# The down product of a decoder layer, with the weight tiles stationary and all 68 tokens moving

## The edit

The stationary operand of the down product becomes a 128 x 64 half of a 128 x 128 weight block, and the moving one is the tile of `hid` with all 68 tokens. The result stands by feature: each of 8 blocks of 128 output features has 68 columns, four blocks in bank 5 and four in bank 6. `h` is copied by VectorE, turned, into `residual_T` (`hT`); two matmuls with the identity as stationary operand open the two banks with it, and every later matmul accumulates. ScalarE copies the first bank out and stores it on its own queue, VectorE copies the second and the sync engine stores it. The host turns the output into rows.

```diff
+        hT = at_("residual_T", CA, [KT, OW])
-        y_rows, y_rows_s = at_("y_rows", SA + 528, [512]), at_("y_rows_smp", SA + 1040, [256])
+        y_T = at_("y_by_feature", SA + 528, [2, KT // 2 * OW])
 # sync engine, at the end
+            sp.wait_ge(y_ok, 1)
+            sp.dma_start(y[:, 4 * OW:], y_T[:, 1]).then_inc(y_stored, 16)
             sp.wait_ge(win_stored, 16 * 2)
+            sp.wait_ge(y_stored, 16)
 # ScalarE, at the end
-            for i in range(2):
-                act.wait_ge(y_ok, i + 1)
-                act.dma_start(y_p[:, 256 * i:256 * i + 256], y_rows[:, 256 * i:256 * i + 256]).then_inc(stored, 16)
-            act.wait_ge(y_ok, 3)
-            act.dma_start(y_s, y_rows_s).then_inc(stored, 16)
+            act.wait_ge(d_ps, 1)
+            nc.scalar.copy(y_T[:, 0], bank[5][:, 0:4 * OW]).then_inc(ya_ok, 1)
+            act.wait_ge(ya_ok, 1)
+            act.dma_start(y[:, 0:4 * OW], y_T[:, 0]).then_inc(stored, 16)
 # VectorE, after the normed transposes, and at the end
+            for i in range(2):
+                V.tensor_copy(p_tiles(hT, KT)[:, 2 * i:2 * i + 2], p_columns(bank[i][:, 0:256])).then_inc(hT_ok, 1)
+            V.tensor_copy(s_tiles(hT, KT), s_columns(bank[5][:, 0:256], 4)).then_inc(hT_ok, 1)
-            dve.wait_ge(d_ps, 1)
-            for i in range(2):
-                t = slice(256 * i, 256 * i + 256)
-                V.tensor_tensor(y_rows[:, t], bank[5][:, t], h_p[:, t], ALU.add).then_inc(y_ok, 1)
-            dve.wait_ge(du_ps, MF // 2)
-            V.tensor_tensor(y_rows_s, bank[6][:, 0:256], h_s, ALU.add).then_inc(y_ok, 1)
+            dve.wait_ge(d_ps, 2)
+            V.tensor_copy(y_T[:, 1], bank[6][:, 0:4 * OW]).then_inc(y_ok, 1)
 # TensorE
                 if s == 1:
                     pe.wait_ge(hln_ok, 1)
+                    pe.wait_ge(hT_ok, 3)
             pe.wait_ge(hid_ok, 4)
+            for q in range(2):
+                mm(bank[5 + q][:, 0:4 * OW], ident, hT[:, 4 * q:4 * q + 4], start=True, stop=True)
             for p in range(0, MF, 2):
...
                 pe.wait_ge(hidt_ok, 2 + 2 * (p // 8))
-                for t in (p, p + 1):
-                    i = rows_p(bank[5], hid[:, t], wide(n, t % 2), t == 0, t == MF - 1)
-                if p == MF - 2:
-                    i.then_inc(d_ps, 1)
-                for t in (p, p + 1):
-                    i = rows_s(bank[6], hid[:, t], wide(n, t % 2), t == 0, t == MF - 1)
-                i.then_inc(du_ps, 1)
+                for q in range(2):
+                    for t in (p, p + 1):
+                        for m in range(4):
+                            i = narrow(bank[5 + q][:, m * OW:m * OW + OW], wide(n, t % 2)[:, 512 * q + 128 * m:512 * q + 128 * m + 128], hid[:, t],
+                                       start=False, stop=True, skip_group_check=True)
+                    if p == MF - 2 and q == 0:
+                        i.then_inc(d_ps, 1)
+                i.then_inc(du_ps if p < MF - 2 else d_ps, 1)
```

More of the change, by code:

```diff
@@ L78, in program @@
 def program(nc, x, late, win, wo, wx, ff, dn, par, cst1, cst2, csel, cpage, pages, table, dk, dv, sk, sv,
-            y_p, y_s, k_new, v_own, v_smp, lf_own, lf_smp, win_k, win_v):
+            y, k_new, v_own, v_smp, lf_own, lf_smp, win_k, win_v):
     f32, i32, f32r = mybir.dt.float32, mybir.dt.int32, mybir.dt.float32r
@@ L260, in program @@
         f_ps, sg_ok, hid_ok, hidt_ps, hidt_ok = sem("ffn_in_psum"), sem("ffn_sigmoid_ready"), sem("hidden_rows_ready"), sem("hidden_T_in_psum"), sem("hidden_ready")
-        du_ps, d_ps, y_ok = sem("down_block_done"), sem("down_in_psum"), sem("y_ready")
+        hT_ok, du_ps, d_ps, y_ok, ya_ok = sem("residual_T_ready"), sem("down_block_done"), sem("down_in_psum"), sem("y_second_half_ready"), sem("y_first_half_ready")
         dve_st, act_st, pool_st = sem("vector_step"), sem("scalar_step"), sem("pool_step")
-        kv_stored, stored, win_stored = sem("own_keys_and_values_stored"), sem("outputs_stored"), sem("windows_stored")
+        kv_stored, stored, win_stored, y_stored = sem("own_keys_and_values_stored"), sem("outputs_stored"), sem("windows_stored"), sem("y_second_half_stored")
         class Steps:
@@ L631, in _ @@
                 nc.scalar.copy(s_tiles(hid[:, base:base + n], n), s_columns(bank[1][:, 0:256], n // 2)).then_inc(hidt_ok, 1)
-            for i in range(2):
-                act.wait_ge(y_ok, i + 1)
-                act.dma_start(y_p[:, 256 * i:256 * i + 256], y_rows[:, 256 * i:256 * i + 256]).then_inc(stored, 16)
-            act.wait_ge(y_ok, 3)
-            act.dma_start(y_s, y_rows_s).then_inc(stored, 16)
+            act.wait_ge(d_ps, 1)
+            nc.scalar.copy(y_T[:, 0], bank[5][:, 0:4 * OW]).then_inc(ya_ok, 1)
+            act.wait_ge(ya_ok, 1)
+            act.dma_start(y[:, 0:4 * OW], y_T[:, 0]).then_inc(stored, 16)
             act.wait_ge(kv_stored, 16 * 2)
-            act.wait_ge(stored, 16 * 6)
+            act.wait_ge(stored, 16 * 4)
         @block.vector
@@ L849, in _, with narrow @@
             mm = nc.tensor.matmul
-            def narrow(out, w_, x_, start, stop):
+            def narrow(out, w_, x_, start, stop, **kw):
                 for g in range(0, 128, 64):
-                    i = mm(out[g:g + 64], w_[:, g:g + 64], x_, start=start, stop=stop)
+                    i = mm(out[g:g + 64], w_[:, g:g + 64], x_, start=start, stop=stop, **kw)
                 return i
@@ L1328 @@
     ins = ["x", "late", "win", "wo", "wx", "ff", "dn", "par", "cst1", "cst2", "csel", "cpage", "pages", "table", "dk", "dv", "sk", "sv"]
-    outs = {"y_p": (128, 512), "y_s": (128, 256), "k_new": (128, 2 * NP, OW), "v_own": (OWN, 2, W), "v_smp": (DS, 2, W), "lf_own": (OWN, H), "lf_smp": (DS, H),
+    outs = {"y": (128, KT * OW), "k_new": (128, 2 * NP, OW), "v_own": (OWN, 2, W), "v_smp": (DS, 2, W), "lf_own": (OWN, H), "lf_smp": (DS, H),
             "win_k": (PAST - DS, W), "win_v": (PAST - DS, W)}
@@ L1337 @@
     tokens = lambda v: v.transpose(0, 3, 2, 1).reshape(NCORES, OW, -1)
-    y_prompt = got["y_p"].reshape(NCORES, 2, OWN, 512).transpose(0, 2, 1, 3).reshape(1, TP, D)
-    y_sample = got["y_s"].reshape(NCORES, 4, 32, 256)[:, :, 32 - DS:].transpose(0, 2, 1, 3).reshape(NCORES, DS, D)
+    y_rows = got["y"].reshape(NCORES, 128, KT, OW).transpose(0, 3, 2, 1).reshape(NCORES, OW, D)
+    y_prompt, y_sample = y_rows[:, 0:OWN].reshape(1, TP, D), y_rows[:, OWN:]
     kf, kd = tokens(got["k_new"][:, :, 0:NP]), tokens(got["k_new"][:, :, NP:])
```

## The computation

```python
def merge_ffn(x, of, od, ga, gb, w_o_fox, w_o_dsw, w_out, norm2_g, w_gate, w_up, w_down):
    B, T, _ = x.shape
    m = (jax.nn.sigmoid(ga) * (of.reshape(B, T, FOX_W) @ w_o_fox)
         + jax.nn.sigmoid(gb) * (od.reshape(B, T, DSW_W) @ w_o_dsw))
    h = x + m @ w_out
    u = rmsnorm(h, norm2_g)
    return h + (jax.nn.silu(u @ w_gate) * (u @ w_up)) @ w_down
```

## Where the time went without the edit

| | before |
|---|---|
| time, median of 3 runs | 357.83 us |
| profiled execution, its own time | 345.7 us |
| span of its slowest core (core 1) | 343.8 us |
| spans of the eight cores | 335.5 to 343.8 us |
| TensorE busy (matmul) | 314.2 us, 91% |
| TensorE busy (weight load) | 186.4 us, 54% |
| VectorE / ScalarE busy | 87.6 / 113.4 us |
| read from HBM | 79.59 MB |

### Its profile

One profiled execution on the slowest core, in us unless ns is written; L12 is line 12 of the kernel. 1 busy time (PEld: TensorE's weight loads), 2 busy tenths in 40 slices (PEclk: granted clock), 3 DMA queues, 4 the chain that ended last, 5 costly groups with the idle time before them and its releaser, 6 DMA issues.

```text
span 343.8 us, 5914 instructions; the slowest of 8 cores (335.5 to 343.8 us)
## 1 busy us (share of the span) xinstructions
PE 314.2 (91%) x2623; PEld 186.4 (54%) x2623; DVE 87.6 (25%) x153; ACT 113.4 (33%) x177; POOL 24.8 (7%) x46
## 2 busy tenths in 40 slices
PE   0579997899999999799959999999999999999996
PEld 0269976588549997588524644433433343443332
DVE  0694314410141344810112713031100202002001
ACT  3655678451412466841104623500220201000000
POOL 3134010010000000000351000000000000000000
PEclk9998998999999999999998999999999999999999
DMA  7999716940238406690389999999999999999001
GB/s 176 306 337 347 278 64 242 309 131 0 93 153 286 205 0 246 144 345 2 45 258 304 321 359 340 336 352 339 323 354 318 304 349 313 344 343 369 34 0 48
DMA packets 14381, 80.94 MB, mean 235 GB/s; under 512 B 2790, under 2 KB 3238, under 8 KB 7122
## 3 DMA queue, kind: packets, MB, share of 16 engines
q1 hardware_dynamic: 11170, 75.05, 65.0%
q0 software_dynamic: 1184, 4.23, 4.4%
q10 hardware_dynamic: 2000, 1.26, 1.5%
HBM read 79.59 MB, written 5.13 MB: 246 GB/s over the span
## 4 chain that ended last, share of the span: by engine, by line
PE 84%; DMA 5%; ACT 3%; issue 3%; DVE 3%; POOL 1%; SPq 1%; ACTq 0%; POOLq 0%
PE psum L909 26%; PE psum L915 15%; PE psum L988 13%; PE psum L932 12%; DMA x_whole<-x 5%; PE psum L902 3%; PE psum L873 2%; PE psum L1016 2%; PE psum L854 1%; PE psum L1084 1%; PE psum L1065 1%; PE psum L1149 1%; POOL x_squared L419 1%; PE psum L1127 1%; PE psum L1105 1%
## 5 line engine op out<-in xcount | busy, mean ns | idle before, releaser
L909 PE MATMUL psum<-unit_place,normed 128*64 128x512 f32 (+1 forms) x192 | 40.4, 563 | 0.0
L651 DVE TENSOR_TENSOR w_rest<-unit_place,w_rounded 128x2048 fp32r<-128x2048 f32 x8 | 18.3, 2289 | 25.6 <-ACT w_rounded L470 25.6
L909 PEld LDWEIGHTS psum<-unit_place,normed 128*64 128x64 f32 x192 | 12.9, 136 | 21.7 <-issue 21.6
L915 PE MATMUL psum<-unit_place,normed 128*32 128x256 f32 x352 | 23.2, 382 | 0.0
L909 PE MATMUL psum<-unit_place,hidden 128*64 128x512 f32 x88 | 21.3, 605 | 0.0
L932 PE MATMUL psum<-x_rounded,w_rounded 128*128 128x258 f32 x128 | 19.1, 305 | 1.1 <-ACT w_rounded L470 1.1
L988 PE MATMUL psum<-w_rounded,x_rounded 128*128 128x512 f32 x64 | 16.5, 399 | 3.8 <-DVE w_rest L651 2.1
L915 PEld LDWEIGHTS psum<-unit_place,normed 128*32 128x32 f32 x352 | 11.1, 109 | 15.2 <-issue 8.9
L932 PEld LDWEIGHTS psum<-x_rounded,w_rounded 128*128 128x128 f32 x128 | 17.5, 202 | 3.3 <-ACT w_rounded L470 2.7
L837 DVE SCALAR_TENSOR_TENSOR ffn_rows<-psum,rstd,ffn_rows 128x512 f32<-128x512 f32 (+1 forms) x3 | 2.1, 707 | 59.6 <-ACT ffn_rows L625 59.6
L932 PE MATMUL psum<-x_rounded,w_rest 128*128 128x258 f32 x128 | 17.1, 284 | 0.1
(11 more groups left out here) (254 smaller groups left out, 421.6 us busy)
## 6 DMA issues: line engine op xcount, KB each, us to landing
unit_place<-win SPq DMA_DIRECT2D x20, 1024.0 KB, 12.0
unit_place<-ff SPq DMA_DIRECT2D x16, 1024.0 KB, 18.7
unit_place<-dn SPq DMA_DIRECT2D x11, 1024.0 KB, 22.0
unit_place<-ff SPq DMA_DIRECT2D x8, 768.0 KB, 20.6
unit_place<-wo SPq DMA_DIRECT2D x4, 1024.0 KB, 13.6
unit_place<-wx SPq DMA_DIRECT2D x4, 1024.0 KB, 16.5
x_whole<-x SPq DMA_DIRECT2D x4, 516.0 KB, 11.7
win_k<-sk SPq DMA_DIRECT2D x1, 2040.0 KB, 17.8
```

What stands on the lines that cost most here:

```text
L651: V.tensor_tensor(ring_rest[s], ring_raw[s], wh[:, q % 2].bitcast(f32), ALU.subtract).then_inc(wl_ok, 1)
L909: i = mm(out[64 * h:64 * h + 64, 0:n], x_[:, 0:OWN], w_[:, n * h:n * h + n], start=first, stop=last)
L915: i = mm(out[32 * j:32 * j + 32, 0:256], x_[:, S0:OW], w_[:, 256 * j:256 * j + 256], start=first, stop=last, skip_group_check=True)
```

## Timing with the edit

Run time went down by 1.6%.

The changed kernel takes 0.9842 of the time of the kernel before, 95% interval 0.9798 to 0.9887. In some executions of either kernel the cores of one die run at a lower clock and the time is some per cent longer; such runs are left out of this ratio and of the ratios and ranges of times in the experiments, which is why the medians of all ten runs of each, 357.31 and 340.39 us, stand further apart. The lowest runs of before lie at 343.79, 344.21, 345.17 and 347.09 us, six of after at 338.92 to 340.62 us. That is a gain of 1.6%, some 5.4 us, where 2.2% was forecast; applied to the 357.83 us of the first three runs the ratio gives 352.2 us, inside the range. A gain of over 2% had been given the greater chance, 0.60, and a time within 2% of before 0.36; the measured ratio lies within 2%, though its interval reaches just past it.

What follows compares the result with a forecast made beforehand. TensorE was taken to bound the kernel where the change acts. Eleven pairs save 9.9 us and the openings add 0.9 us: -9.0 us gives 348.8 us; about one microsecond for pauses makes 350.0 us, range 346.5 to 355.0 us.

Steps and rivals of the forecast that it cites:

- A gain of over 2%: Whole kernel: the outcome of being faster by over 2%, given chance 0.60.
- a time within 2% of before: Whole kernel: the outcome of a time within 2% of before, given chance 0.36.
- the bound: From the gate and up products to the end: TensorE is busy without a gap, DMA engines idle at about 320 us.
- The gain of 9.0 us: Down product: eleven pairs save 9.9 us, the two opening matmuls add 0.9 us together, sum -9.0 us.
- the rate of the query product: Down product, rate taken from the second query product: 128 records take 3.94 us, so a pair's 64 take 1.97 us.
- opening the banks: Start of the down product: two opening matmuls of 272 columns add an estimated 0.9 us together.
- pauses in issue: Down product: TensorE standing idle on "issue" in the dense instruction stream, allowed about one microsecond.
- The prediction's own example: First query product: TensorE stood idle for 2.13 us on "issue" after 111 of 128 records.
- The rival's argument: Down product: a 2.13 us pause every 128 of 704 records costs 11.7 us, ending at 360.5 us; slower by over 2%: 0.04.
- the second query product: Query product of the same length as the first, under heavy DMA traffic: no such pause, so five pauses unlikely.

## Afterwards

### Why the prediction was right, and which term was too small

**Direction, and the bound.** The prediction said that TensorE's time per pair of tiles is all that counts near the end, as the last weights lie in place early. The direction came out: the kernel is 1.6% faster (ratio 0.9842, interval 0.9798 to 0.9887), and the end behind the last matmul is the same 2.8 us as before. For the weights it holds, as no pause was a wait for one. It doesn't hold for the loads of the weights, which delayed TensorE's instructions.

**The gain of 9.0 us.** It was reckoned as 11 pairs at 1.97 us, the rate of the query product, in the place of 2.87 us, less 0.9 us for opening the banks. Once the DMA engines are quiet a pair takes 1.92 us. With the down weights never loaded (and old ones multiplied in their place), so that the DMA engines are quiet all through, the stage takes 23.0 us instead of 32.3, a gain of 9.3 us, and the kernel's ratio is 0.9746. The opening took 1.11 us, from 305.04 to 306.15. On quiet DMA engines the sum was right to 0.3 us.

**The term that was too small.** "I add about one microsecond for pauses in issue": on six cores, all but 2 and 3, the stage takes 26.4 to 29.5 us, 3.4 to 6.5 us above the 23.0 us. 2.9 to 4.5 us of that are the two pauses, and where the clock falls behind them another 1.6 us (15.11 - 13.47); some 0.5 us is left, which no run takes apart (on core 0, 26.40 - 23.0 - 2.94). The microsecond didn't follow from the prediction's own rows: it held one or two pauses possible, and the one that it had seen in the kernel before took 2.13 us. Two of that size are 4.3 us, and the pauses measured 2.9 to 4.5 us. That the time still fell inside the range is owed to its width, 346.5 to 355.0 us. With them the gain in the stage is 2.8 to 5.9 us, and 1.6% of the kernel's time was measured where 2.2% was forecast.

**The cause.** TensorE ran out of instructions while weights streamed in. The form that won on arithmetic issues 128 weight loads and matmuls, 256 instructions, in 3.9 us, and needs the next block of 16 KB by then. While weights stream in, the block comes later: on the six cores TensorE entered the block behind the first pause and the one behind the second 6.15 to 7.80 us apart. Before, 24 records went with a pair of 2.87 us, so a block lasted 256 / 48 x 2.87 = 15.3 us by the records alone (in the trace the blocks came 12.9 and 14.5 us apart on core 0), and no pause was in the stage. That the traffic makes the pauses, three runs show: without the loads of the down weights both pauses vanish; with the same loads, though nothing waits for them, both return (ratio 0.9866); with 5 MB more behind them the later crossings pause as well, and the kernel takes 1.0031 of the time before. That it is instructions that run short, the packets of the instruction queue show. Each of the twelve pauses of the six cores ended 1.29 to 1.57 us after the end of such a packet, whether the pause lasted 0.35 or 3.83 us; with the loads that nothing waits for and with the 5 MB more it was 1.23 to 1.63 us after it, at every pause. The prediction's own example, the 2.13 us in the first query product of the kernel before, ended 1.55 us after one. A fourth run fits, but proves little by itself: with half as many instructions for the same product there is no pause (though the stage takes 40.9 us, as each of its records takes 112 ns). In the changed kernel's stretch from 306 to 318 us two blocks came on core 0, at 308.37 and 314.63 us, 6.3 us apart; in the kernel without the down loads they came 4.1 us apart, 14 slices of 0.3 us in this view, about as fast as they were used:

```profile
DMA  0000000000000020000000000000200000000000
GB/s 0 0 0 0 0 0 0 0 0 0 0 0 0 0 55 0 0 0 0 0 0 0 0 0 0 0 0 0 55 0 0 0 0 0 0 0 0 0 0 0
DMA packets 2, 0.03 MB, mean 3 GB/s; under 512 B 0, under 2 KB 0, under 8 KB 0
```

(303 to 315 us, in 40 slices, of the kernel without the down loads: each of the two marks is one block.) The Trainium skill, "Runtime: NRT & Kernel Launch", section "Instruction fetch mechanics", says that an engine's instructions are refilled in 16 KiB blocks of 256 by a DMA queue of its own, and that crossing a block is mostly hidden. The trace agrees on the block, 16,384 bytes; on the cost it agrees only with quiet DMA engines; with bulk loads a crossing showed pauses of up to 3.83 us, and the measurement decides.

**The rival's argument.** The prediction named a pause in the dense stream of instructions, without its cause, as the way to 360.5 us at five or six pauses, and held that one or two were possible since the loads end a third of the way through. Two it was, and for that reason: with loads going on to about 332 us there were one to three more. It took the second query product, 128 records without a pause, as evidence for their rarity, but 128 records are one block, which holds hardly one crossing.

**The clock.** The prediction didn't foresee it. After second pauses of 2.73, 3.83 and 3.28 us three of six cores dropped to 1.2 GHz for part of the next 4 to 8 us; with the down weights never loaded all eight cores did the same 448 records in 13.47 to 13.52 us, at full clock. The Trainium skill, "TensorE: Matmul & The Clock Gate", section "HAM oscillation — how this bites in real kernels", says that waits between short runs of matmuls throttle the clock. The trace agrees: the mean granted clock was 0.57 in the 4 us behind the pause of 2.73 us. Why a core with pauses of 0.48 and 3.00 us kept its clock isn't shown.

### What to carry to other kernels

Count instructions per microsecond when a product is recast into many small matmuls, not only its columns: here 256 instructions in 3.9 us ran free on a quiet chip and paused under some 340 GB/s of loads, where the next block took 6.15 to 7.80 us. Dense instruction streams belong where bulk DMA is over, and a reference stretch for a rate must be longer than one block of instructions. A dense form can also undo itself if someone later adds traffic beside it: 5 MB more, for which TensorE never waited, took the whole gain.

### What the runs showed of the hardware that was not expected

- A float32 record with 128x128 stationary and 68 columns moving takes 112 ns; two of 128x64 on the two halves of the columns take 60 ns together. Halving the instructions this way cost 14.5 us of the stage against the changed kernel (40.9 against 26.4 us on core 0).
- Most of a block's delay under load lies ahead of its packet. The packet itself takes 0.9 to 1.6 us in the changed kernel and 0.9 to 1.4 us with the down weights never loaded, and TensorE goes on 1.2 to 1.6 us after the end of the packet that it waited for. What grows is the time from TensorE's crossing into a block to the start of the next packet: 0.05 to 1.4 us with the down weights never loaded, 3.7 to 4.8 us behind the first pause of the changed kernel. What in the traffic holds it back no run here shows.
- In the changed kernel the first pause is short (0.35 to 1.03 us), the second long (2.18 to 3.83 us), and with the longer traffic core 0 showed 0.93 and then 2.30 us after them. That fits one block on its way at a time: a pause is the 6 to 8 us between two blocks less the time in which TensorE uses one up. The block before the 0.93 us lasted 6.2 us, as the clock was low and the turns were in it; the next, at full clock, lasted 4.0 us. The block before the first pause may hold the opening, 1.1 us for 8 instructions; where it began isn't shown.
